# Expert weights loaded as 256 rows of one matrix, two neighbouring rows per partition

**Profiler page.** How to read it: one execution, slowest core, us unless ns; L and a number is a source line. 1 busy time by engine, 2 the same in 40 slices (tenths; PEclk the granted TensorE clock), 3 DMA queues, 4 the chain that set the end, 5 groups by cost and what they waited for, 6 DMA issues and landing times.

```text
span 817.2 us, 22876 instructions
## 1 busy us (share of the span) xinstructions
PE 748.4 (92%) x9776; PEld 412.8 (51%) x9777; DVE 305.3 (37%) x803; ACT 187.4 (23%) x394; POOL 38.3 (5%) x102
## 2 busy tenths in 40 slices
PE   6899877789999988989999999999999999998982
PEld 6454553474654466635653644644636544653431
DVE  6799669996022264111211111201111111211147
ACT  5534431200032133022111021201112021202123
POOL 2000000000010001100000000000000000000000
PEclk9999998957999977999999999999999999999997
DMA  8920469820149995999999999999999999999941
GB/s 328 392 91 2 186 245 384 340 91 23 35 157 348 331 374 193 404 409 407 411 410 410 409 411 410 410 410 410 411 410 406 411 410 410 410 410 410 403 180 79
DMA packets 73230, 261.09 MB, mean 320 GB/s; under 512 B 10668, under 2 KB 10716, under 8 KB 70104
## 3 DMA queue, kind: packets, MB, share of 16 engines
q1 hardware_dynamic: 71032, 257.17, 80.1%
q0 software_dynamic: 1552, 2.99, 1.0%
q10 hardware_dynamic: 592, 0.14, 0.1%
HBM read 252.49 MB, written 9.17 MB: 320 GB/s over the span
## 4 chain that ended last, share of the span: by engine, by line
PE 80%; DVE 10%; DMA 4%; issue 3%; ACT 2%; ACTq 1%; POOL 0%; SPq 0%; DVEq 0%; POOLq 0%
PE ps L1325 28%; PE ps L1332 14%; PE ps L1317 10%; PE ps L1231 7%; PE ps L1046 5%; DMA ring<-in_moe_w_up 4%; DVE sreg L1709 3%; PE ps L1291 3%; PE ps L1167 3%; DVE scan_t L1701 3%; PE ps L1104 2%; PE ps L1380 1%; PE ps L1404 1%; PE ps L1034 1%; PE ps L939 1%
## 5 line engine op out<-in xcount | busy, mean ns | idle before, releaser
L1325 PE MATMUL ps<-ring,vreg 128*32 128x512 f32 x1952 | 216.7, 597 | 11.3 <-DMA ring<-in_moe_w_up 4.9
L1325 PEld LDWEIGHTS ps<-ring,vreg 128*32 128x32 f32 x1952 | 63.2, 110 | 156.1 <-issue 143.6
L1886 DVE TENSOR_TENSOR vreg<-vreg,ps 128x256 f32<-128x256 f32 x48 | 17.3, 417 | 218.7 <-ACT vreg L866 218.7
L1317 PEld LDWEIGHTS ps<-vreg,sreg 128*128 128x128 f32 x720 | 82.7, 192 | 12.6 <-issue 12.6
L1317 PE MATMUL ps<-vreg,sreg 128*128 128x96 f32 x720 | 86.0, 276 | 0.0
L1904 DVE COPY vreg<-ps 32x256 f32<-32x256 f32 x90 | 38.1, 424 | 100.5 <-PE ps L1332 98.2
L889 ACT ACTIVATE vreg<-ps 32x256 f32<-32x256 f32 x90 | 33.6, 373 | 140.4 <-PE ps L1332 138.5
L1332 PE MATMUL ps<-ring,vreg 128*32 128x256 f32 x1088 | 61.0, 380 | 0.4 <-issue 0.4
L1231 PE MATMUL ps<-ring 128*128 128x512 f32 x128 | 59.0, 620 | 1.5 <-issue 0.7
L866 ACT ACTIVATE vreg<-ps 128x256 f32<-128x256 f32 x48 | 15.0, 385 | 194.9 <-PE ps L1325 194.9
L1709 DVE TENSOR_TENSOR sreg<-sreg,scan_t 128x128 f32<-128x128 f32 x190 | 46.6, 284 | 2.1
(11 more groups left out here) (312 smaller groups left out, 730.8 us busy)
## 6 DMA issues: line engine op xcount, KB each, us to landing
ring<-in_moe_w_gate SPq DMA_DIRECT2D x112, 512.0 KB, 13.0
ring<-in_moe_w_up SPq DMA_DIRECT2D x112, 512.0 KB, 14.2
ring<-in_moe_w_down SPq DMA_DIRECT2D x64, 512.0 KB, 11.1
ring<-in_w_ada SPq DMA_DIRECT2D x16, 1024.0 KB, 7.5
sreg<-in_moe_w_down SPq DMA_DIRECT2D x32, 512.0 KB, 12.0
ring<-in_w_ada SPq DMA_DIRECT2D x16, 512.0 KB, 11.9
ring<-in_ssm_w_glu SPq DMA_DIRECT2D x8, 1024.0 KB, 13.4
tmat<-in_moe_w_down SPq DMA_DIRECT2D x16, 512.0 KB
```

Of the source, the lines that this page charges most:

```text
L1317: last = pe.matmul(bank[:, col * CAP:(col + 1) * CAP], h2[:, t, k * P:(k + 1) * P], onehot[:, t, :], start=(t == 0), stop=(t == NT - 1))
L1325: last = pe.matmul(ps[t][32 * j:32 * j + 32, :], xgT[:, k, 32 * t:32 * t + 32], w[:, :, 256 * j:256 * j + 256], start=(k == 0), stop=(k == ...
L1886: tt(act_a[:, t, :], sg[:, t, :], ps[t][:, 256:512], ALU.mult).then_inc(prod_done, 1)
```

**Starting point.**

| what | us |
|---|---|
| median of 3 runs | 815.2 |
| the 3 runs | 814.47, 815.2, 821.3 |
| the profiled execution, its span (no other time of it is listed) | 817.2 |
| TensorE matmul busy (PE) | 748.4 (92%) |
| VectorE busy (DVE) | 305.3 (37%) |
| ScalarE busy (ACT) | 187.4 (23%) |

**Computes.**

```python
def moe(h, router_w, router_b, w_gate, w_up, w_down):       # h = rms_norm(x) * (1 + sc2) + sh2
    t = h.reshape(-1, 1024)                                  # 384 tokens
    scores = jax.nn.sigmoid(t @ router_w)                    # 16 experts, in 4 groups
    ...                                                      # best group, top 2 in it -> combine (n, e)
    g = jnp.einsum("nd,edf->nef", t, w_gate)                 # w_gate, w_up, w_down: (16, 1024, 1024)
    u = jnp.einsum("nd,edf->nef", t, w_up)
    a = jax.nn.silu(g) * u * combine[:, :, None]
    return jnp.einsum("nef,efd->nd", a, w_down)
```

**Change tried.** Units 0 to 3 hold w_gate, 4 to 7 w_up, 8 to 11 w_down, each 256 rows: partition p holds rows 2p and 2p+1 of them, 8 KB side by side, in one transfer of 1 MB. Gate and up become matmuls of their own, of 256 columns into the two halves of the same bank. The order of rows is matched by writing h2 in that order, by the layout of router_w, and by reading the activations with a step of two where they are transposed. Place 9 is waited for ahead of 8 when an expert's weights are refilled.

```diff
@@ load of the router
-            sp.dma_start(rw, router_w.rearrange("(k p) e -> p k e", p=P)).then_inc(ld_route, 16)
+            sp.dma_start(rw.rearrange("p (q h) e -> p q (h e)", h=2),
+                         router_w.rearrange("(q p h) e -> p q (h e)", p=P, h=2)).then_inc(ld_route, 16)
@@ load_unit (QU = 4)
-                for h in ((1, 0) if u == KT else (0, 1)):
-                    if u < KT:
-                        src = of_pair((w_gate, w_up)[h])[:, u * P:(u + 1) * P, :]
-                    else:
-                        k = 2 * (u - KT) + h
-                        src = of_pair(w_down)[:, k * P:(k + 1) * P, :]
-                    sp.dma_start(unit_of(u, odd)[:, h * D:(h + 1) * D], src.rearrange("a p n -> (a p) n")
-                                 ).then_inc(landed(u, odd), 16)
+                which, q = divmod(u, QU)
+                src = of_pair((w_gate, w_up, w_down)[which])[:, q * 2 * P:(q + 1) * 2 * P, :]
+                sp.dma_start(unit_of(u, odd), src.rearrange("a (p h) n -> (a p) (h n)", h=2)
+                             ).then_inc(landed(u, odd), 16)
@@ load_both
-                for u in range(SINGLE, NU):
-                    sp.wait_ge(unit_free, before + (int(odd) * NU + u + 1 - 2 * NU))
+                for u in (6, 7, 9, 8, 10, 11):
+                    if u != 8:
+                        sp.wait_ge(unit_free, before + (int(odd) * NU + u + 1 - 2 * NU))
                     load_unit(u, i, odd)
@@ TensorE
-            def gate_up(k, t, odd):
-                w = unit_of(k, odd).rearrange("p (a n) -> p a n", a=2)
+            def gate_up(u, h, t, odd):
+                part, q = divmod(u, QU)
                 for j in range(4):
-                    last = pe.matmul(ps[t][32 * j:32 * j + 32, :], xgT[:, k, 32 * t:32 * t + 32],
-                                     w[:, :, 256 * j:256 * j + 256], start=(k == 0), stop=(k == KT - 1))
+                    last = pe.matmul(ps[t][32 * j:32 * j + 32, 256 * part:256 * part + 256],
+                                     xgT[:, 2 * q + h, 32 * t:32 * t + 32],
+                                     unit_of(u, odd)[:, h * D + 256 * j:h * D + 256 * j + 256],
+                                     start=(u == 0 and h == 0), stop=(q == QU - 1 and h == 1), skip_group_check=True)
@@ expert
-                for k in range(KT):
-                    wait_unit(k, it, two, odd)
-                    gate_up(k, 0, odd)
-                    gate_up(k, 1, odd).then_inc(unit_free, 1)
+                for u in range(2 * QU):
+                    wait_unit(u, it, two, odd)
+                    for h in range(2):
+                        for t in range(2):
+                            last = gate_up(u, h, t, odd)
+                    last.then_inc(unit_free, 1)
...
-                        last = pe.transpose(out, act_a[:, t, c2 * P:(c2 + 1) * P], ident[:])
+                        last = pe.transpose(out, act_a[:, t, :].rearrange("p (n c) -> p c n", c=2)[:, c2], ident[:])
@@ VectorE
+            def by_unit_rows(a):
+                return a.rearrange("p (q n h) -> p q h n", q=2, h=2)
+
             def modulate(t, src, dst, rows4, done):
                 for b in range(2):
                     c2 = slice(512 * b, 512 * b + 512)
-                    step(stt(dst[:, t, c2], src[:, t, c2], stat[:, 4 + t:5 + t], rows4[b], ALU.mult, ALU.mult))
-                    tt(dst[:, t, c2], dst[:, t, c2], rows4[2 + b], ALU.add).then_inc(done, 1)
+                    step(stt(prod, src[:, t, c2], stat[:, 4 + t:5 + t], rows4[b], ALU.mult, ALU.mult))
+                    tt(dst[:, t, c2].rearrange("p (q h n) -> p q h n", q=2, h=2), by_unit_rows(prod),
+                       by_unit_rows(rows4[2 + b]), ALU.add).then_inc(done, 1)
+                    dve.wait_ge(done, 2 * t + b + 1)
```

More of the change, by code:

```diff
@@ L73 @@
 SINGLE = 6
+QU = 4
 MAGIC = 12582912.0
@@ L1339, in wait_unit @@
                 if u < SINGLE:
-                    pe.wait_ge(ld_unit[u], it * 32 + 32)
+                    pe.wait_ge(ld_unit[u], it * 16 + 16)
                 else:
-                    pe.wait_ge(landed(u, odd), two * 16 + 32)
+                    pe.wait_ge(landed(u, odd), two * 8 + 16)
             def third_gate_up(it, two, odd):
-                for k in range(KT):
-                    wait_unit(k, it, two, odd)
-                    gate_up(k, 2, odd)
+                for u in range(2 * QU):
+                    wait_unit(u, it, two, odd)
+                    for h in range(2):
+                        gate_up(u, h, 2, odd)
             def third_down(it, two, odd):
```

**Forecast.** TensorE and the weight stream were taken as bounding the kernel together; 3.0 + 1 - 4.9 gave about -1 us with a faster stream, 0 to +1 us with it unchanged: 815.5 us, 8 times in 10 between 810 and 821.

**Effect.** Slower: a run takes 14.5% more time than it did.

The changed kernel takes 938.0 us (935.95 to 938.73, 4 runs) against 814.9 us: ratio 1.145, 95% interval 1.141 to 1.150. It is slower by 123 us, far outside the forecast range.

A forecast was written before the change was run, and what follows sets the result against it.

The forecast's parts named there:

- What bounds the kernel: While the experts run, TensorE (busy 39.64 of 40 us) and the weight stream (410 GB/s) were both taken as nearly full.
- Each wide matmul becomes two narrow ones: Gate and up on TensorE: 0.14 us more per two-tile expert, 0.4 us per three-tile expert, 3.0 us in all.
- 8 KB pieces could run at 424 GB/s: Weight stream: 8 KB descriptors at the earlier w_glu load's rate; 3% on the stream's 458 us would be 15 us.
- TensorE can give back only its 4.9 us of waits for weights: With a faster stream TensorE would end the stage, so the gain is limited to its 4.9 us of waits.
- Under 1 us more on VectorE: Ahead of routing, strided h2 writes and one more wait should add under 1 us, estimated from 0.7 us operations.
- The strongest way to slower: Narrow gate-and-up matmuls at 58.4 ns, not 55, add some 15 us: about 829 us; slower by over 1% had chance 0.11.

**Why the prediction was wrong.**

The main cause: splitting each 512-column gate-and-up matmul into two of 256 makes TensorE's loop code 768 instructions longer per pass of two experts (1,752 to 2,520, matmuls and weight loads). Before, the loop stayed on the engine and no instruction packet moved between 400 and 720 us; now 45 packets of 16 KB do, and TensorE stops up to three times a pass. Each of its 20 stops over 2 us ahead of gate and up ends 1.2 to 1.7 us after such a packet has. The split alone, put into the kernel before, took 934.3 us against 938.0 for the whole change, and the whole change without the split 815.5 us. The kernel before with equally much code that never runs took 973.8 us; the change with its loop cut back to the length of before, by leaving out the third tile's code, took 806.3 us. A skip as long as that of the changed kernel, in a loop of the length of before, left the kernel at 817.5 us, so it is the length of the loop and not the jump.

The sum of what was measured, span to span (817.2 to 935.9, +118.7 us): the chain of waits has 97.9 us in issue stops of over 1 us, against 4.3 before, so +93.6; the waits for weights go, -4.9; and the gate-and-up matmuls are busy 284.8 us instead of 251.3, +33.5, hardly any of it for their form: two experts with three tiles that no stop came ahead of took 20.72 and 20.75 us for them, against 20.60 to 20.81 before, while the clock is at 1.2 GHz for some 3 us behind most stops. That makes +122 us, 3 more than the spans differ by; those 3 were not traced.

Point by point:

- What bounds the kernel: TensorE and the stream at once, the stream deciding only in the last expert. This described the kernel before well, and was read as if those were the only two things that could bound the kernel after. The third was the engine's own code, of which the profile before showed only an absence: no instruction packets in the loop.
- Each wide matmul becomes two narrow ones, 3.0 us in all. This is the step that failed. It priced the array's time and left out that twice the matmuls are twice the instructions, in a loop. As array time it was nearly right: with a short loop 256 narrow matmul records took 13.81 to 14.02 us where 14.08 was forecast, and the two three-tile experts of the changed kernel with no stop ahead of them took 20.72 and 20.75 us where 21.0 was. It was off by the stops and the low clock behind them, some 125 us.
- 8 KB pieces could run at 424 GB/s. 422 was measured, against 410, in the change without the third tile's code, and in the change without the split in five of eight windows of 40 us. The changed kernel got little of it: with TensorE stopped, places stayed full, and the stream came to 333 GB/s from 400 to 720 us.
- TensorE can give back only its 4.9 us of waits for weights. All of the change but the split came to a ratio of 0.995 (0.991 to 0.999), some 3 us, and left 1.2 us of such waits, in keeping with that.
- Under 1 us more on VectorE. The last tile's h2 took four operations of 0.69 to 0.75 us, one after the other, where the second and third had overlapped: 2.98 us instead of 2.87, from the first one's start to the last one's end. This held, and did not matter.
- The strongest way to slower: narrow matmuls at 58.4 ns instead of 55, 829 us. The wrong rival: their rate was not the trouble (13.81 to 14.02 us for 256 is 54 to 55 ns each), and it stopped at 829.

Two traits of the stops were seen, not isolated. They are mostly about 5 us while the stream of weights runs, and 2.3 us in the first and the last expert, where it stood at 4 GB/s: a chain line and a window of the changed kernel in the last.

```profile
886.14 2.34 issue
```

```profile
885.00:889.00 4.00, 1.65 (x28) 0.46 (x21) 2.54 (x6) 2.24 (x6) 0.18 (x1) 0.89 0.01 4
```

The packets' times say where the difference lies: in the stop at 886.14 the code's packet starts 0.08 us after the stop does, in the one at 386.23 it starts 2.46 us after, and it then takes 0.93 and 0.96 us. So it is the start of the packet that comes late. This fits a fetch that has to pass the same queues as the weights; no run took the stream away, so it is not shown. Nor was the exact limit: a loop of 1,752 matmul and weight-load instructions stayed on the engine, one of 1,880 was fetched anew. The Trainium skill gives 2048 instructions for TensorE in "Runtime: NRT & Kernel Launch", section Instruction fetch mechanics. Here the usable length ended below 1,880, not counting waits and register work; how many those are was not measured, so the two figures can't be compared more closely.

**What to carry to other kernels.**

Count the instructions of a loop's body, skipped branches included, as one counts its buffers: a change that doubles the calls at equal array time is not free once the loop no longer stays on its engine. The test in a profile is quick: the instruction queue should be silent while the loop runs; if it moves, idle time marked issue behind jumps is its price, and the low clock behind most stops comes on top. Where code is the limit, dead branches count like live ones (973.8 us with dead code, 934.3 us with as much live code), so the code of a rare case is best kept short or outside the loop; no run here moved it out, but the change without it took 806.3 us, with three third tiles less to do.

**What the runs showed that was not expected.**

- A loop of about 1,750 matmul and weight-load instructions ran from 400 to 720 us, four whole passes of two experts and parts of two more, without one instruction packet; 128 more, never executed, cost about 92 us (910.7 against 818.9).
- Code that is only skipped can cost more than code that is executed: 973.8 us with dead code, 934.3 us with live code of the same length. In the first the skips were twice as long and the stops at the jump back reached 8.07 us; all six of those over 6 us held two packets, where the changed kernel's held one. Why was not isolated.
- Two rows of 4 KB side by side in one partition, in transfers of 1 MB, arrived at 422 GB/s; single rows, in transfers of 512 KB, at 410. The size of the pieces and that of the transfers were not parted.
